# Small parameter tensors of a four-layer trunk: their layout in memory and the loads that bring them in

## What was changed

The host lays ten small tensors out as they lie in SBUF, partitions first. Each is then loaded by one DMA whose rows are contiguous. The 62 loads of `CDW4`, the 32 loads of `WSF` (done twice) and the 8 of `BSROWS` become one each, with zeros that two memsets wrote before now part of the data. `late_consts2` is merged into `late_consts`, so its loads come behind the first x tiles instead of before the third step.

```diff
-    cload(GPRE[:, :, :], norm_pre.rearrange("l (k p) -> p l k", p=128), "GPRE", **NCD)
+    cload(GPRE[:, :, :], p_gpre, "GPRE")
     dve_copy(IDB[:, :], IDENT[:, :], [T("IDENT")], [T("IDB")])
-    S.op(DVE, lambda: nc.vector.memset(CDW4[:, :, :, :], 0.0), writes=[T("CDW4")])
...
     def late_consts():
-        cload(GPOST[:, :, :], norm_post.rearrange("l (k p) -> p l k", p=128), "GPOST", **NCD)
-        cload(CAW[:, :, :, :], conv_a_w.rearrange("l t (g p) -> p l t g", p=128), "CAW", **NCD)
-        cload(PSC[:, :, :], pool_scale.rearrange("l (g p) -> p l g", p=128), "PSC", **NCD)
+        cload(GPOST[:, :, :], p_gpost, "GPOST")
+        cload(CAW[:, :, :, :], p_caw, "CAW")
+        cload(PSC[:, :, :], p_psc, "PSC")
         cload(INVC[:, :], c_invc, "INVC")
-
-    def late_consts2():
         cload(TRIL[:, :], c_tril, "TRIL")
         cload(BMASK[:, :], c_bmask, "BMASK")
         cload(IDREP[:, :], c_idrep, "IDREP")
         cload(SEL[:, :, :], c_sel, "SEL", q="pool")
-        cload(CDB[:, :, :], conf_dw_b.rearrange("l (g p) -> p l g", p=128), "CDB", **NCD)
...
-        items = []
-        for i in range(2):
-            for s_ in range(4):
-                nm = 8 if s_ < 3 else 7
-                for m_ in range(nm):
-                    items.append((CDW4[32 * s_:32 * s_ + 32, i, m_, :], conf_dw_w[i, 4 * m_ + s_, :].rearrange("(q c) -> c q", c=32), NCD))
-        group_dma(items, "CDW4")
+        cload(CDB[:, :, :], p_cdb, "CDB")
+        cload(CLG[:, :, :], p_clg, "CLG")
+        cload(CLB[:, :, :], p_clb, "CLB")
+        cload(CDW4[:, :, :, :], p_cdw4, "CDW4")
+        groups["CDW4"] = [T("CDW4")]
...
-            bst = group_dma([(BSROWS[:, 8 * s:8 * s + 8], sgu_b[i, :, 0:8], NCD) for s in range(8)], "BSROWS")
+            cload(BSROWS[:, :], p_bsrows[i], "BSROWS")
+            bst = [T("BSROWS")]
...
-            S.op(DVE, lambda: nc.vector.memset(WSF[:, :, :], 0.0), writes=[T("WSF")])
-            items = []
-            for g in range(4):
-                for s in range(8):
-                    items.append((WSF[8 * s:8 * s + 8, g, 8 * s:8 * s + 8], sgu_w[i, g, 0:8, 0:8].rearrange("a b -> b a"), NCD))
-            wt = group_dma(items, "WSF")
+            cload(WSF[:, :, :], p_wsf[i], "WSF")
+            wt = [T("WSF")]
...
-                    stp.pre = (lambda: (late_consts2(), sgu_setup(), load_params(1))) if bi == 2 else None
+                    stp.pre = (lambda: (sgu_setup(), load_params(1))) if bi == 2 else None
```

More of the change, by code:

```diff
@@ L154, in build_program @@
     st_d = din("st_d", [2, 16, 30, 512])
-    norm_pre = din("norm_pre", [4, 1024])
-    norm_post = din("norm_post", [4, 1024])
+    p_gpre = din("p_gpre", [128, 4, 8])
+    p_gpost = din("p_gpost", [128, 4, 8])
+    p_caw = din("p_caw", [128, 2, 3, 4])
+    p_psc = din("p_psc", [128, 2, 4])
+    p_cdb = din("p_cdb", [128, 2, 4])
+    p_clg = din("p_clg", [128, 2, 4])
+    p_clb = din("p_clb", [128, 2, 4])
+    p_cdw4 = din("p_cdw4", [128, 2, 8, 16])
+    p_wsf = din("p_wsf", [2, 64, 4, 64])
+    p_bsrows = din("p_bsrows", [2, 4, 64])
     w_in = [din("w_in_even", [2, 1024, 3072]), din("w_in_odd", [2, 1024, 3072])]
     w_out = [din("w_out_even", [2, 1024, 1024]), din("w_out_odd", [2, 1024, 1024])]
-    conv_a_w = din("conv_a_w", [2, 3, 512])
     pool_w = din("pool_w", [2, 4, 128, 128])
-    pool_scale = din("pool_scale", [2, 512])
     sgu_ln_g = din("sgu_ln_g", [2, 512])
@@ L165, in build_program @@
     sgu_b = din("sgu_b", [2, 4, 128])
[L166 to L169, removed]
     c_ident = din("c_ident", [128, 128])
@@ L354, in late_consts2 @@
         cload(SEL[:, :, :], c_sel, "SEL", q="pool")
-        cload(CDB[:, :, :], conf_dw_b.rearrange("l (g p) -> p l g", p=128), "CDB", **NCD)
-        cload(CLG[:, :, :], conf_ln_g.rearrange("l (g p) -> p l g", p=128), "CLG", **NCD)
-        cload(CLB[:, :, :], conf_ln_b.rearrange("l (g p) -> p l g", p=128), "CLB", **NCD)
-        items = []
-        for i in range(2):
-            for s_ in range(4):
-                nm = 8 if s_ < 3 else 7
-                for m_ in range(nm):
-                    items.append((CDW4[32 * s_:32 * s_ + 32, i, m_, :], conf_dw_w[i, 4 * m_ + s_, :].rearrange("(q c) -> c q", c=32), NCD))
-        group_dma(items, "CDW4")
+        cload(CDB[:, :, :], p_cdb, "CDB")
[3 more added lines that the diff above has]
+        groups["CDW4"] = [T("CDW4")]
     def load_params(l):
@@ L1068 @@
     shared["c_bmask"] = ((jj[:, None] // 8 == jj[None, :] // 8) & (jj[:, None] % 8 <= jj[None, :] % 8)).astype(np.float32)
+    npre, npost = shared.pop("norm_pre"), shared.pop("norm_post")
+    caw, psc = shared.pop("conv_a_w"), shared.pop("pool_scale")
+    cdw, cdb = shared.pop("conf_dw_w"), shared.pop("conf_dw_b")
+    clg, clb = shared.pop("conf_ln_g"), shared.pop("conf_ln_b")
+    c_ = np.ascontiguousarray
+    shared["p_gpre"] = c_(npre.reshape(4, 8, 128).transpose(2, 0, 1))
+    shared["p_gpost"] = c_(npost.reshape(4, 8, 128).transpose(2, 0, 1))
+    shared["p_caw"] = c_(caw.reshape(2, 3, 4, 128).transpose(3, 0, 1, 2))
+    shared["p_psc"] = c_(psc.reshape(2, 4, 128).transpose(2, 0, 1))
+    shared["p_cdb"] = c_(cdb.reshape(2, 4, 128).transpose(2, 0, 1))
+    shared["p_clg"] = c_(clg.reshape(2, 4, 128).transpose(2, 0, 1))
+    shared["p_clb"] = c_(clb.reshape(2, 4, 128).transpose(2, 0, 1))
+    wpad = np.zeros((2, 32, 512), np.float32)
+    wpad[:, 0:31, :] = cdw
+    shared["p_cdw4"] = c_(wpad.reshape(2, 8, 4, 16, 32).transpose(2, 4, 0, 1, 3).reshape(128, 2, 8, 16))
+    sw = shared["sgu_w"]
+    wsf = np.zeros((2, 64, 4, 64), np.float32)
+    for s_ in range(8):
+        wsf[:, 8 * s_:8 * s_ + 8, :, 8 * s_:8 * s_ + 8] = sw[:, :, 0:8, 0:8].transpose(0, 3, 1, 2)
+    shared["p_wsf"] = wsf
+    shared["p_bsrows"] = c_(np.tile(shared["sgu_b"][:, :, 0:8], (1, 1, 8)))
     shared["c_idrep"] = np.tile(np.eye(32, dtype=np.float32), (4, 1))
```

## The computation

```python
def even_layer(x, hist_a, hist_b, start_pos, pre_g, post_g, w_in, w_out, conv_w, pool_w, pool_scale):
    h = rms_norm(x, pre_g)
    z = jnp.einsum("btd,de->bte", h, w_in)
    zb, zc, zh, ga, p, gb = jnp.split(z, 6, axis=-1)
    ya, new_a = short_conv_mixer(zb, zc, zh, ga, hist_a, conv_w)
    yb, new_b = multiscale_pool_mixer(p, gb, hist_b, pool_w, pool_scale, start_pos)
    o = jnp.einsum("bte,ed->btd", jnp.concatenate([ya, yb], axis=-1), w_out)
    return x + rms_norm(o, post_g), new_a, new_b

def odd_layer(...):
    ...
    yc, vn = chunk_sgu_mixer(u, v, gc, ln_g, ln_b, w_s, b_s)        # tril(w_s) times LN(v), plus b_s
    yd, new_d = conformer_conv_mixer(za, zb, gd, hist_d, dw_w, dw_b, cln_g, cln_b)   # 31 taps
    ...
```

## Where the time went without the edit

| | |
|---|---|
| median time (2 runs, 2160.25 to 2190.1 us) | 2175.17 us |
| profiled execution, its own time | 2147.45 us |
| its span (slowest core, core 5) | 2146.4 us |
| spans of the eight cores | 2124.6 to 2146.4 us |
| mean granted TensorE clock of core 5 (share of full speed) | 0.825 |
| busy share of the span: TensorE, VectorE, ScalarE, GpSimd | 72%, 45%, 30%, 10% |
| chain that ended last, share of the span: TensorE, SyncE queue, DMA | 44%, 6%, 3% |
| DMA packets in all, of these under 512 bytes | 132,913, 58,016 |

### One profiled run, no edit

How to read it: one execution, slowest core, us unless ns; L and a number is a source line. 1 busy time by engine, 2 the same in 40 slices (tenths; PEclk the granted TensorE clock), 3 DMA queues, 4 the chain that set the end, 5 groups by cost and what they waited for, 6 DMA issues and landing times.

```text
span 2146.4 us, 41654 instructions; the slowest of 8 cores (2124.6 to 2146.4 us)
## 1 busy us (share of the span) xinstructions
PE 1542.6 (72%) x16528; PEld 1221.0 (57%) x16528; DVE 957.4 (45%) x1747; ACT 639.7 (30%) x1069; POOL 204.3 (10%) x265
## 2 busy tenths in 40 slices
PE   3232698677787589856877756987787788878776
PEld 2231577455565577744655545765565577756554
DVE  1131475334444456633444425564434467443443
ACT  1020222333332323233333222323333232323332
POOL 1001001000001200100000101011000120100000
PEclk8565799678988689967888878989888799988898
DMA  9821106500007400560000590046001710800001
GB/s 179 107 9 11 27 1 91 94 5 1 1 1 122 68 17 1 82 101 6 2 1 1 84 214 38 2 61 101 1 1 30 108 33 1 131 9 2 1 2 79
DMA packets 132913, 98.03 MB, mean 46 GB/s; under 512 B 58016, under 2 KB 124852, under 8 KB 132658
## 3 DMA queue, kind: packets, MB, share of 16 engines
q0 software_dynamic: 68704, 67.64, 21.7%
q1 hardware_dynamic: 64018, 27.73, 5.7%
HBM read 152.18 MB, written 12.71 MB: 77 GB/s over the span
## 4 chain that ended last, share of the span: by engine, by line
PE 44%; DVE 24%; issue 13%; ACT 8%; SPq 6%; DMA 3%; POOL 2%; DVEq 1%; ACTq 0%; POOLq 0%
PE PP L610 14%; PE PP L907 13%; DVE TB L297 7%; SPq L104 6%; ACT TB L293 5%; PE PMX L791 4%; DVE OG L297 3%; DVE YB L297 2%; DVE TB L312 2%; PE PP L768 2%; DVE YB L300 2%; PE PP L808 2%; DMA TB<-xp 1%; ACT OG L293 1%; PE PS L516 1%
## 5 line engine op out<-in xcount | busy, mean ns | idle before, releaser
L610 PE MATMUL PP<-H,RING 128*128 128x256 bf16 (+1 forms) x7040 | 766.7, 275 | 48.6 <-ACT MS L293 18.7
L610 PEld LDWEIGHTS PP<-H,RING 128*128 128x128 bf16 x7040 | 638.3, 107 | 152.4 <-issue 54.8
L907 PE MATMUL PP<-YB,RING 128*128 128x256 bf16 (+1 forms) x2560 | 298.5, 288 | 127.4 <-DVE YB L297 55.9
L907 PEld LDWEIGHTS PP<-YB,RING 128*128 128x128 bf16 x2560 | 243.7, 111 | 179.8 <-issue 134.0
L293 ACT ACTIVATE TB<-PP 128x1024 f32<-128x1024 f32 (+3 forms) x229 | 191.0, 834 | 434.8 <-PE PP L610 322.4
L293 ACT ACTIVATE OG<-PP,GPOST 128x256 f32<-128x256 f32 (+1 forms) x320 | 142.1, 444 | 304.0 <-PE PP L907 281.0
L535 POOL TENSOR_TENSOR RSM<-MS,MHALF 128x2 f32<-128x2 f32 (+1 forms) x80 | 70.5, 881 | 1277.8 <-ACT MS L293 1094.8
L300 DVE SCALAR_TENSOR_TENSOR H<-X,GPRE,PS 128x256 bf16<-128x256 f32 (+1 forms) x320 | 140.4, 439 | 34.9 <-PE PS L553 4.8
L297 DVE TENSOR_TENSOR OG<-OG,PS 128x2048 f32<-128x2048 f32 (+1 forms) x40 | 78.7, 1968 | 137.1 <-PE PS L553 137.1
L293 ACT ACTIVATE TB<-TB,CLB,CLG 128x256 f32<-128x256 f32 (+1 forms) x80 | 45.6, 570 | 247.5 <-DVE TB L297 241.3
L540 DVE TENSOR_SCALAR DG<-IDENT,RSM 128x128 f32<-128x128 f32 (+1 forms) x72 | 20.5, 285 | 217.4 <-POOL RSM L535 213.7
(11 more groups left out here) (121 smaller groups left out, 1435.5 us busy)
## 6 DMA issues: line engine op xcount, KB each, us to landing
RING<-w_in_even POOLq DMA_DIRECT2D x24, 1024.0 KB, 13.0
RING<-w_in_odd POOLq DMA_DIRECT2D x24, 1024.0 KB, 13.3
TB<-xp SPq DMA_DIRECT2D x16, 512.0 KB
RING<-w_out_even POOLq DMA_DIRECT2D x8, 1024.0 KB, 11.2
RING<-w_out_odd POOLq DMA_DIRECT2D x8, 1024.0 KB, 19.5
y_p<-TB SPq DMA_DIRECT2D x16, 512.0 KB
STG<-st_d SPq DMA_DIRECT2D x8, 240.0 KB
cd_s<-st_d SPq DMA_DIRECT2D x4, 352.0 KB
```

The source lines that it names most:

```text
L610: ins = nc.tensor.matmul(view[:, g, :], lhsT=RING[:, slot, k, g * 128:(g + 1) * 128], rhs=H[:, hs, k, 0:n], start=(k == 0), stop=(k == 7))
L907: ins = nc.tensor.matmul(view[:, g, :], lhsT=RING[:, slot, k, g * 128:(g + 1) * 128], rhs=YB[:, ys, k, 0:n], start=(k == 0), stop=(k == 7))
```

## Forecast, written ahead of the run

The prediction took the SyncE queue, not any compute engine, to bound the first 230 us; 30 + 63 + 10, or 103 us, off 2175 led to a forecast of 2070 us, range 2035 to 2105.

## On the chip

Change in run time: -4.2%.

The changed kernel takes 2069.83 us (median of 12 runs) where the kernel before takes 2161.28 (median of 10): a ratio of 0.9583, 95% interval 0.9558 to 0.9607, or about 90 us less (85 to 96 by the interval). In four of the 12 runs the cores of one die had a lower clock; the medians are of all runs, the ratios leave such runs out. The profiled execution spans 2065.1 us (slowest core 3) against 2146.4 (slowest core 5). The median span of the cores of either die falls from 2139.6 and 2133.2 us to 2054.0 and 2053.7.

A forecast was written before the change was run, and what follows sets the result against it.

The forecast's parts named there:

- The main cause: In the first 230 us the SyncE queue, not any compute engine, binds the kernel; the change takes its slow issues away.
- the second stretch: From ScalarE's last second-step work near 144 us to the third step's first eviction at 228.14: of 84 us about 63 go.
- The first stretch: First step, TensorE idle 35.6 us after its first projection: 30 us off, and 10 for the first x tile.
- the wait for the first step's history st_b: TensorE idles 35.6 us after its first projection, st_b's load standing behind CAW and PSC; 30 us come off.
- an earlier first x tile: At the start, the first x tile no longer lands behind GPRE's 4096 elements, which may give 10 us.
- The rival, a lower granted clock: Mean clock falls from 0.825 to 0.70, TensorE's 944 us on the chain grow by 169, about 2240 us; slower: chance 0.01.

## Review

### Why the prediction was right in its total, and where its terms were off

The forecast was 2070 us, the measured time 2069.83; that it lies so close is luck. The forecast subtracted 103 us from a median of two runs, 2175.17, and rounded 2072 to 2070; over ten runs the kernel before takes 2161.28, 14 us less, and the medians lie 91.5 apart, 11.5 less than 103. These errors cancel.

**The main cause was named rightly.** The SyncE queue issued its loads one behind the other, and the many scattered ones held it for tens of us while the engines waited for what stood behind them. With only the odd layers' loads (CDW4, WSF, BSROWS and three vectors) made single and contiguous, at their old place, one issue of 0.42 us stood in place of 62 that took 36.40, and the time fell to 0.963 of the kernel before, 2075.06 us against 2154.75 in the same set of runs; with only the even layers' four loads so, to 0.994, 2140.28 us; with the scattered loads only moved to the front, as the change moves them, it rose to 1.008. With CDW4 in 62 loads again, but of contiguous rows, these took 30.94 us, so their number counts for more than their pieces. So the new layout, one contiguous load each, paid, and the second stretch (the wait ahead of the third step) carried most of it. Moving the scattered loads paid nothing; what the move is worth in the new layout no run shows apart.

**The second stretch, forecast at 63 us, measured 62.9.** The argument was that 84 us between the second step's last work and the third step's first eviction would shrink to about 20 us of chained work on the eight gating tiles. It shrank to 21.3, and with the odd layers' loads alone changed the third step came 65.9 us earlier on the same core. That the size fits to a tenth is luck: core by core the stretch lost 57 to 80 us. Nor was all that remained work on the tiles: VectorE stood 4.18 us waiting for one more small load, the bias row BSROW. In the time the odd layers' loads were worth more than 63 us, 80 (68 to 93) by the ratio; the mean of the cores gained 71.0.

**The first stretch, forecast at 30 + 10 = 40 us, measured 21.1.** This is the term that was mis-sized. It had two parts, 30 us for the wait for the first step's history st_b and 10 for an earlier first x tile. The second was about right where it arose: with GPRE contiguous the first transpose of x started at 7.46 us instead of 23.27 and the first projection at 39.68 instead of 52.29, 12.6 us earlier. But both parts end at the same next wait, so they do not add. Nor did the contiguous loads ahead of st_b cost 0.4 us of issue each: they took 0.5 to 3.3; st_b was still issued at 27.64 us, before the first projection ended, as argued. The prediction granted that "the weight ring is still filling then and may gate the next projections for some us", and took 5.6 us off for it; it should have asked what the next wait was. The small table PW stood on the GpSimd queue behind nine weight chunks of 1 MB, and in the kernel before it landed 78.6 us after its issue at 9.55, at 88.2 us; the wait for st_b, which ended at 89.71, had hidden it. With st_b there at 43.94 us, TensorE waited 18.76 us for PW, until 87.56, and the output projection followed at 89.94. Counted from 88.2, the same 2.4 us allow a lead of no more than some 20 us over the 111.06 of the kernel before (an estimate from these figures). With PW loaded first, the first output projection started 12 us earlier and then waited for its own weight chunks, 4.95 and 5.21 us: the ring's filling is the floor below. In the time even the 21 us do not all show: the four loads alone gave some 14 us (5 to 22).

**A cost of 6.9 us was not forecast at all.** An earlier CDW4 lets GpSimd build WP (the odd layers' tap matrices) during the second step, beside VectorE's own tap instructions; these took 7.3 us instead of 2.4. With the build moved one step ahead they took 2.4 again, though in the time, 2066.5 us, the gain did not stand clear. The prediction followed what the loads release only along the queue, not on the other engines.

**The rival, a lower granted clock, did not come.** The mean granted clock of the slowest core went from 0.825 to 0.831 of full speed, and TensorE's busy time stayed, 1542.6 and 1546.9 us.

### What to carry to other kernels

On a queue that takes its loads in order, look for the issue that lasts tens of us and for what stands behind it; count both the number of small loads and the pieces in each: here each of 62 contiguous loads took half a us of the queue, and with 4-byte pieces the time was longer and varied by core. Before taking a wait off the sum, name the wait that ends next after it: an input that lands late behind a bulk transfer is hidden as long as something else is later. And when loads land earlier, follow what they set free on every engine: work that was harmless in an idle stretch may land beside the work that is on the chain.

### What the runs showed of the hardware

- VectorE beside GpSimd: four tap instructions of 128x64 took 2.43 us instead of 0.74 and eight took 4.87 instead of 1.65 while GpSimd built WP; GpSimd itself was no slower (eight products in 9.37 us, 9.36 where VectorE was not at its taps). It seems to depend on where the operands lie: beside the same build, with only the odd layers' loads changed, a VectorE product of two SBUF operands took 0.75 us instead of 0.43, and one with an operand in PSUM its usual 0.41. The Trainium skill, SBUF — State Buffer, section "Who interferes with whom", says that a VectorE instruction with two SBUF inputs contends with a GpSimd one that reads SBUF, and one with at most one SBUF input, outside the two-port modes, does not. The product and the eight taps, with two SBUF inputs each, and the instruction with a PSUM operand agree. The four taps have one SBUF input and a scalar and were slowed too; whether they ran in a two-port mode no run here shows.
- A load of many 4-byte pieces need not hold its own issue but a later one: GPRE and GPOST, of 4096 elements each, were issued in 0.42 and 0.45 us, but the eight loads of x behind GPRE took 14.17 us to issue instead of 5.45, and CAW, of 3072 elements, behind GPOST held the queue for 34.23. How much of that was CAW's own was not separated. The Trainium skill, DMA: Bandwidth & Descriptors, section "Why small descriptors are slow (HBM only)", names a fixed overhead for every packet and fixed bytes of descriptor data for every DMA operation. The trace agrees in direction only, with the queue free once the same bytes come in 128 rows (CAW in 0.78 us).
- How long such loads take depends on the core: the same 62 loads of 512 pieces took 36.4 to 49.6 us in the kernel before, 36 to 54.7 with the even layers' loads changed (long on cores 4 and 5, a neighbouring pair) and 49.3 to 54.8 on all cores when moved ahead. As 62 contiguous loads they took 30.8 to 31.3 on every core. What sets the difference from core to core was not tried.
